# Four expert rows per step instead of two between dot products, GELU and TensorE

## The chip, the cores and the metric

The kernel runs on one core of a Trainium2 chip. The metric is the time on the device in microseconds (us). The kernel before takes 3326.72 us, the median of 3 runs (3323.98 to 3336.59).

A core has TensorE (PE: matrix multiplications into PSUM; its weight loads are listed as PEld), VectorE (DVE), ScalarE (ACT), GpSimd (POOL) and SyncE (SP). They run their instruction lists in parallel and meet at semaphores. Sixteen DMA engines move data between HBM and the on-chip SBUF.

## The reference

One layer of a trunk for 640 tokens (128 prompt, 512 latent; width 1024): three token mixers (HGRN2, Hyena, RWKV-7), merged by gates and projected, and then the part that the change touches, the retrieval of experts (PEER). For each block of 128 tokens `hb`:

```python
q = (hb @ p_wq).reshape(128, 8, 2, 64)
s1 = einsum('thd,nd->thn', q[:, :, 0], p_key1)
s2 = einsum('thd,nd->thn', q[:, :, 1], p_key2)
v1, i1 = top_k(s1, 16)
v2, i2 = top_k(s2, 16)
cand = (v1[..., :, None] + v2[..., None, :]).reshape(128, 8, 256)
sc, ci = top_k(cand, 16)
expert = take(i1, ci // 16) * 128 + take(i2, ci % 16)
gate = softmax(sc)
act = gelu(einsum('td,thkd->thk', hb, u_tab[expert]))
out = einsum('thk,thkd->td', gate * act, v_tab[expert])
```

Each token picks 8 x 16 = 128 experts out of 16384. For each it needs a row `u` (a dot product with the token) and a row `v` (added with the weight gate x gelu(dot)). Tables and arithmetic are float32. A final RMSNorm closes the trunk.

## The kernel before, in words

The program runs stage after stage: start, HGRN2, Hyena, RWKV-7 with the merge of the prompt tokens, and `peer_stage` (from about 1520 us on). Only `peer_stage` uses the constant that is changed.

There the 640 tokens are five chunks of 128 tokens, one token per partition (`NCH` = 5). A chunk has 128 slots (`SLOTS`), one expert of each token. A gather on GpSimd's queue (L2471) fetches for one slot the joined row (u, v), 8 KB, for all 128 partitions: 1 MB. The ring `rows` has 8 places (`RING`), so a chunk is 16 turns (`TURNS`) of 8 slots. Within a turn the slots are worked on in groups of `BATCH` = 2, `PER` = 4 groups per turn:

- VectorE waits for each row of the group and forms its dot product with the token (L2851, `tensor_tensor_reduce`, in the trace CUSTOM_DVE_ANT_0 and a short read of the accumulator). It then signals `dots_done` (L2855).
- ScalarE takes the GELU of the whole group (L2651, `act8`).
- VectorE multiplies it by the gates (L2861, `weight`), and signals `w_done`.
- ScalarE makes for each slot of the group a diagonal matrix of the weights (L2656, `diag`).
- TensorE waits for each slot's row and diagonal and adds diag x v to the sum in PSUM (L2576, two `matmul` calls, four instructions in the trace), and signals `v_used`.
- GpSimd waits for `v_used` of that slot and issues the gather of the same ring place for the next turn (L2469 to L2471).

Between turns the engines have other work, placed by hand. VectorE routes the tokens of the next chunk (top-16 and the experts' numbers, L2762 to L2819), dealt out by `ROUTING` and `share`: in chunk 0 over parts of its turns, in chunk 1 over turns 0 to 14, in chunks 2 and 3 over turns 1 to 14, in chunk 4 none. It also adds residuals and scales the result of the chunk before. TensorE does in chunk 0, after each turn, the projections of the latent tokens (`AFTER`: four `branch` tiles, two `out` tiles or two `q` tiles, L2522, L2530, L2544), whose weights SyncE loads. In chunk 0 slots 2 and 6 of each turn (`BY_VECTOR`) are added by VectorE itself (L2869), after the product of their group, and not by TensorE. At the end of a chunk ScalarE copies the sum from PSUM (L2667, `take_y`), which waits for the chunk's last matmul, and then takes the softmax of the next chunk's gates (L2644) and goes on with its turns. Chunk 4 runs in hardware loops (`Fori`), one pass per turn.

Of the kernel before, what the change touches and what calls it, by code (L numbers as in the profile page):

```python
# [102 lines left out]
def bc(ap, shape):  # L103
    return ap.broadcast_to(shape)
# [2233 lines left out]

RING = 8
TURNS = SLOTS // RING  # L2340
BATCH = 2
PER = RING // BATCH


def peer_stage(nc, K, A, x3, h_tok0, keys):


    with ExitStack() as ctx:
# [76 lines left out]
        with nc.Block() as block:  # L2425
# [208 lines left out]
            def _(act):  # L2634
# [11 lines left out]
                def turn(c, i, first=False):  # L2646
                    g = i + c * TURNS
                    for b in range(PER):
                        o = slice(b * BATCH, (b + 1) * BATCH)
                        act.wait_ge(dots_done, g * PER + (b + 1))  # L2650
# [108 lines left out]
            def _(dve):  # L2759
# [25 lines left out]
                def rows_of(c, hs):  # L2785
                    if c >= 3:
                        dve.wait_ge(w_done, (c - 2) * TURNS * (RING // BATCH))
                    nc.vector.tensor_tensor(gate[:, c % 3, hs], best[:, hs], bc(best[:, hs, 0:1], shape(hs)[:3]),
# [53 lines left out]
                def turn(c, i, part=None):  # L2842
# [3 lines left out]
                    for b in range(PER):  # L2846
                        q = g * PER + b
                        o = slice(b * BATCH, (b + 1) * BATCH)
                        for r in range(o.start, o.stop):
# [3 lines left out]
                                                           accum_out=dot8[:, r:r + 1]).then_inc(u_used, 1)  # L2853
                        dve.wait_ge(u_used, (q + 1) * BATCH)
                        dve.sem_inc(dots_done, 1)  # L2855
# [3 lines left out]
                        if part != 0:  # L2859
                            dve.wait_ge(diag_done, (q - 1) * BATCH)  # L2860
                        nc.vector.tensor_tensor(weight[:, o], act8[:, o],  # L2861
# [286 lines left out]
```

## Time and profile before

| | |
|---|---|
| median of 3 runs | 3326.72 us (3323.98 to 3336.59) |
| the profiled execution | 3326.72 us |
| its span | 3324.9 us |
| TensorE busy | 2788.3 us (84%) |
| VectorE busy | 1886.5 us (57%) |
| ScalarE busy | 790.3 us (24%) |
| GpSimd busy | 855.0 us (26%) |
| gathers (queue q0) | 671.13 MB, 49.6% of 16 engines' span |
| all DMA | 801.73 MB, mean 241 GB/s |
| L2576 on TensorE | 2432 instructions, 1174.5 us, 637 ns each |
| L2851 on VectorE | 640 dots, 774.2 us, 1225 ns each |
| L2651 on ScalarE | 320 GELUs, 65.0 us, 203 ns each |
| L2656 on ScalarE | 640 diagonals, 222.1 us |

Busy time is the sum of the instructions' durations on one engine. It does not say what the end waits for: the chain of waits does, and the windows of a stretch tell which engine is full there. A number in square brackets at the end of a timeline row is the idle time of the engine before the instruction, with what ended it. The granted clock is TensorE's, as a share of its full rate.

### The profile page before, as it was taken

The numbers are of one execution on the slowest core, as the hardware profiler recorded it, in microseconds if no ns is written. First come the engines' busy times: TensorE is split into PE (matmuls) and PEld (weight loads), VectorE is DVE, ScalarE is ACT, GpSimd is POOL, SyncE is SP. The second block draws the span as 40 slices with busy tenths as digits, with TensorE's granted clock in tenths as the row PEclk, the third lists the DMA queues.
The fourth block names the chain that finished last, engine by engine and source line by source line (L and its number), as shares of the span: only waits on it lengthen the run. The fifth ranks groups of instructions, "written<-read, shape, count | busy, mean of one in ns | idle before, by whom it ended". The sixth has DMA issues, their size and how long they took to land.

```text
span 3324.9 us, 44012 instructions
## 1 busy us (share of the span) xinstructions
PE 2788.3 (84%) x15826; PEld 1586.0 (48%) x15826; DVE 1886.5 (57%) x4200; ACT 790.3 (24%) x1700; POOL 855.0 (26%) x812
## 2 busy tenths in 40 slices
PE   6989989898999999888898967777777777877776
PEld 4756665676666666665343423333333333323322
DVE  1018977544333333235777578786776577665554
ACT  2113333014222222132123122222212221222122
POOL 0000000000000000001333444445444544455552
PEclk8999997999999999799999988889898999899999
DMA  5202230211111111066898999999999999999997
GB/s 200 63 36 86 99 107 15 95 51 48 33 33 33 33 33 36 12 229 247 341 358 344 360 378 387 403 380 416 379 413 408 421 387 411 409 421 413 420 420 288
DMA packets 139461, 801.73 MB, mean 241 GB/s; under 512 B 15543, under 2 KB 26551, under 8 KB 53912
## 3 DMA queue, kind: packets, MB, share of 16 engines
q0 software_dynamic: 92160, 671.13, 49.6%
q1 hardware_dynamic: 47128, 128.24, 11.3%
q8 instruction: 116, 1.90, 0.2%
q14 instruction: 57, 0.47, 0.0%
HBM read 785.42 MB, written 13.89 MB: 240 GB/s over the span
## 4 chain that ended last, share of the span: by engine, by line
DMA 20%; PE 13%; DVE 10%; issue 6%; POOL 3%; ACT 2%; POOLq 0%; DVEq 0%; ACTq 0%; SPq 0%; PEldq 0%
DMA pr_rows<-in_p_uv,pr_now 18%; PE pr_psy L2576 9%; DVE pr_rows L2851 4%; POOL pr_rows L2471 3%; PE pr_pss L2544 2%; DMA pr_mg<-gate_scratch 1%; PE pr_pss L2522 1%; PE pr_pss L2530 1%; DVE pr_top_i L2770 1%; DMA pr_w<-in_w_branch 1%; ACT pr_diag L2656 1%; DVE pr_top L2767 1%; ACT pr_act L2651 1%; DVE pr_weight L2861 0%; DVE pr_best_i L2770 0%
## 5 line engine op out<-in xcount | busy, mean ns | idle before, releaser
L2576 PE MATMUL pr_psy<-pr_rows,pr_diag 128*128 128x512 f32 x2432 | 1174.5, 637 | 348.6 <-ACT pr_diag L2656 343.9
L2471 POOL DMA_INDIRECT pr_rows<-in_p_uv,pr_now x640 | 761.0, 1189 | 938.1 <-PE pr_psy L2576 824.8
L2576 PEld LDWEIGHTS pr_psy<-pr_rows,pr_diag 128*128 128x128 f32 x2432 | 479.3, 203 | 1034.3 <-issue 656.7
L2851 DVE CUSTOM_DVE_ANT_0 pr_rows<-pr_rows,h_tok 128x1024 f32<-128x1024 f32 x384 | 465.5, 1225 | 257.3 <-DMA pr_rows<-in_p_uv,pr_now 255.3
L2851 DVE CUSTOM_DVE_ANT_0 pr_rows<-pr_rows,pr_part 128x1024 f32<-128x1024 f32 x256 | 308.7, 1224 | 124.4 <-DMA pr_rows<-in_p_uv,pr_now 121.7
L1858 POOL TENSOR_TENSOR yT<-rw_sys,rw_bmask 128x128 f32<-128x128 f32 x40 | 18.1, 453 | 1311.5 <-DVE rw_sys L1957 1311.5
L2651 ACT ACTIVATE pr_act<-pr_dot 128x2 f32<-128x2 f32 x320 | 65.0, 203 | 1110.3 <-DVEq L2855 1110.2
L1363 PE MATMUL rw_gate_ps<-hT,rw_gate_w 128*128 128x320 f32 x768 | 268.7, 472 | 2.8 <-ACT rw_gate L1352 2.8
L2656 ACT ACTIVATE pr_diag<-con,pr_weight 128x128 f32<-128x128 f32 x640 | 222.1, 394 | 107.5 <-DVE pr_weight L2861 104.8
L1363 PEld LDWEIGHTS rw_gate_ps<-hT,rw_gate_w 128*128 128x128 f32 x768 | 133.3, 194 | 58.4 <-issue 16.8
L423 PE MATMUL hg_ps<-hT,hg_w 128*128 128x320 f32 x512 | 140.5, 438 | 13.7 <-DMA hg_w<-in_w_in 13.7
L2861 DVE TENSOR_TENSOR pr_weight<-pr_act,pr_gate 128x2 f32<-128x2 f32 x320 | 51.8, 162 | 154.8 <-ACT pr_act L2651 154.6
L423 PE MATMUL rw_ps<-hT,rw_w 128*128 128x320 f32 x480 | 131.7, 438 | 6.8 <-DMA rw_w<-in_w_in 6.8
L423 PEld LDWEIGHTS hg_ps<-hT,hg_w 128*128 128x128 f32 x512 | 98.7, 193 | 55.2 <-DMA hg_w<-in_w_in 13.9
L423 PEld LDWEIGHTS rw_ps<-hT,rw_w 128*128 128x128 f32 x480 | 92.4, 193 | 46.0 <-DMA rw_w<-in_w_in 7.2
L1796 ACT ACTIVATE yT<-rw_ring 128x320 f32<-128x320 f32 (+1 forms) x144 | 61.7, 435 | 215.4 <-PE rw_ring L1668 160.6
L608 PE MATMUL hg_psy<-hT,hg_hy_w 128*128 128x320 f32 x320 | 98.6, 451 | 12.1 <-ACT yT L569 7.4
L2522 PE MATMUL pr_pss<-yT,pr_w 128*128 128x512 f32 x192 | 89.1, 624 | 21.2 <-DMA pr_w<-in_w_branch 21.2
L501 DVE COPY hg_i<-hg_psi 128x512 f32<-128x512 f32 x5 | 3.5, 692 | 177.8 <-PE hg_psi L481 177.8
L1668 PEld LDWEIGHTS rw_ring<-yT 64*64 64x64 f32 x2880 | 89.6, 135 | 16.9 <-issue 12.3
L1668 PE MATMUL rw_ring<-yT 64*64 64x64 f32 x2880 | 97.2, 220 | 0.1
L1957 DVE TENSOR_TENSOR rw_sys<-rw_ring,rw_mask 128x576 f32<-128x576 f32 x80 | 56.9, 753 | 56.0 <-PE rw_ring L1652 56.0
(432 smaller groups left out, 3311.4 us busy)
## 6 DMA issues: line engine op xcount, KB each, us to landing
hg_ada_w<-in_w_ada SPq DMA_DIRECT2D x16, 1024.0 KB, 5.1
rw_gate_w<-in_w_in SPq DMA_DIRECT2D x24, 512.0 KB, 4.2
pr_rows<-in_p_uv,pr_now POOLq DMA_INDIRECT x640, 11.9
st_ada_w<-in_w_ada SPq DMA_DIRECT2D x4, 2048.0 KB, 17.6
hg_w<-in_w_in SPq DMA_DIRECT2D x16, 512.0 KB, 3.6
rw_w<-in_w_in SPq DMA_DIRECT2D x15, 512.0 KB, 3.7
gate_scratch<-rw_gate SPq DMA_DIRECT2D x24, 320.0 KB, 4.2
mg_w<-in_w_branch SPq DMA_DIRECT2D x12, 512.0 KB, 8.7
```

What stands on the lines that cost most here:

```text
L423: last = nc.tensor.matmul(self.ps[:, i % self.BANKS, c, 0:HALF], self.w[:, i % self.RING, k], self.K.hT[:, k, c * HALF:(c + 1) * HALF], st ...
L608: last = nc.tensor.matmul(ps_y[:, 0:HALF], hy_w[:, i % 2, k], K.hT[:, k, c * HALF:(c + 1) * HALF], start=(k == 0), stop=(k == KD - 1))
L1363: last = nc.tensor.matmul(gate_ps[:, c, 0:HALF], gate_w[:, i % 2, k], K.hT[:, k, c * HALF:(c + 1) * HALF], start=(k == 0), stop=(k == KD - 1))
L1668: last = nc.tensor.matmul(out[hp, c], l[hp, c], r[hp, c], start=True, stop=True)
L1796: use.read(nc.scalar.activation(dst[rows], chunks(key, t)[rows], ACT.Copy), key)
L2471: nc.gpsimd.indirect_dma_start(out=rows[:, r].rearrange("p u d -> p (u d)"), out_offset=None, in_=A["p_uv"], in_offset=bass.IndirectOffset ...
L2522: last = nc.tensor.matmul(tile(what, i), wpair(i // 2)[:, i % 2, k], K.yT[b][:, k, LP:T], start=(k == 0), stop=(k == KW - 1))
L2544: last = nc.tensor.matmul(tile(what, i), w[:, (PAIRS + KD + i) % RINGW, k], hs_[:, k], start=(k == 0), stop=(k == KD - 1))
L2576: last = nc.tensor.matmul(ps_y[:, c % 2, a], diag[:, r], rows[:, r, 1, a * 512:(a + 1) * 512], start=(first and r == 0), stop=False, skip_ ...
L2651: nc.scalar.activation(act8[:, o], dot8[:, o], ACT.Gelu_apprx_tanh).then_inc(gelu_done, 1)
L2656: nc.scalar.activation(diag[:, r], K.ident, ACT.Copy, scale=weight[:, r:r + 1]).then_inc(diag_done, 1)
L2851: nc.vector.tensor_tensor_reduce(out=rows[:, r, 0], in0=rows[:, r, 0], in1=h_tok[c % 2], scale=1.0, scalar=0.0, op0=ALU.mult, op1=ALU.add, ...
```

## The change

One constant goes from 2 to 4. `PER` follows from it and becomes 2. All loops over groups (`turn` of ScalarE and of VectorE), the widths of the GELU and of the gate product, and the counts that the semaphore waits compare against are written in these two names.

```diff
 RING = 8
 TURNS = SLOTS // RING
-BATCH = 2
+BATCH = 4
 PER = RING // BATCH
```

VectorE, the loop over the turns of chunk 4. The rows with `pr_rows,pr_dot` are the dot product of one slot, those with `pr_dot 128x1` read its accumulator, and `pr_weight` is the gate product. Before:

```order
L2851 ISA pr_rows,pr_dot<-pr_rows,h_tok 128x1024
L2851 ISA pr_dot 128x1
L2851 ISA pr_rows,pr_dot<-pr_rows,h_tok 128x1024
L2851 ISA pr_dot 128x1
L2854 ISA
L2860 ISA
L2861 ISA
L2861 TENSOR_TENSOR pr_weight<-pr_act,pr_gate 128x2
```

Now:

```order
L2851 ISA pr_rows,pr_dot<-pr_rows,h_tok 128x1024
L2851 ISA pr_dot 128x1
L2851 ISA pr_rows,pr_dot<-pr_rows,h_tok 128x1024
L2851 ISA pr_dot 128x1
L2851 ISA pr_rows,pr_dot<-pr_rows,h_tok 128x1024
L2851 ISA pr_dot 128x1
L2851 ISA pr_rows,pr_dot<-pr_rows,h_tok 128x1024
L2851 ISA pr_dot 128x1
L2854 ISA
L2860 ISA
L2861 ISA
L2861 TENSOR_TENSOR pr_weight<-pr_act,pr_gate 128x4
```

The product of the first two slots has moved behind the dot products of two more, and it is four wide.

ScalarE in the first turn of chunk 0, from the softmax (L2644) to the `Tanh` that opens gates (L2678); `pr_act` is the GELU and `pr_diag` the diagonals. Before:

```order
L2644 ACTIVATE pr_gate<-pr_gate 128x32
L2651 ACT_TABLE_LOAD
L2651 ACTIVATE pr_act<-pr_dot 128x2
L2656 ACTIVATE pr_diag<-con,pr_weight 128x128 x2
L2651 ACTIVATE pr_act<-pr_dot 128x2
L2656 ACTIVATE pr_diag<-con,pr_weight 128x128 x2
L2651 ACTIVATE pr_act<-pr_dot 128x2
L2656 ACTIVATE pr_diag<-con,pr_weight 128x128 x2
L2651 ACTIVATE pr_act<-pr_dot 128x2
L2656 ACTIVATE pr_diag<-con,pr_weight 128x128 x2
L2678 ACTIVATE pr_mg<-pr_mg 128x512 x4
```

Now:

```order
L2644 ACTIVATE pr_gate<-pr_gate 128x32
L2651 ACT_TABLE_LOAD
L2651 ACTIVATE pr_act<-pr_dot 128x4
L2656 ACTIVATE pr_diag<-con,pr_weight 128x128 x4
L2651 ACTIVATE pr_act<-pr_dot 128x4
L2656 ACTIVATE pr_diag<-con,pr_weight 128x128 x4
L2678 ACTIVATE pr_mg<-pr_mg 128x512 x4
```

One GELU now stands ahead of four diagonals. The lists of TensorE, GpSimd and SyncE are the same as before.

## Rows read from the trace of the kernel before

**Rows 1.** The expert stage by token chunk: start:end, length, each engine's busy time and count, granted clock, DMA share, GB/s.

```profile
1542.00:1978.00 436.00, 374.58 (x853) 162.06 (x851) 298.09 (x650) 97.86 (x250) 158.66 (x151) 0.93 0.90 355
1978.00:2321.00 343.00, 261.95 (x579) 111.73 (x579) 267.98 (x725) 86.81 (x220) 158.44 (x147) 0.89 0.98 397
2321.00:2653.00 332.00, 255.16 (x576) 107.23 (x575) 224.34 (x545) 77.96 (x211) 154.45 (x144) 0.92 0.99 405
2653.00:2985.00 332.00, 254.31 (x577) 107.21 (x577) 224.19 (x545) 78.97 (x213) 161.13 (x145) 0.93 1.00 407
2985.00:3307.00 322.00, 242.58 (x536) 96.68 (x536) 170.68 (x335) 74.63 (x208) 164.62 (x136) 0.98 0.98 406
```

**Rows 2.** The chain that ended last, one turn of the last chunk: start, length, what.

```profile
3066.36 12.60 DMA pr_rows<-in_p_uv,pr_now
...
3080.93 0.41 ACT pr_diag L2656
3081.39 2.00 PE pr_psy L2576 x4
...
3084.18 0.96 POOL pr_rows L2471
...
3086.32 12.61 DMA pr_rows<-in_p_uv,pr_now
```

**Rows 3.** Issue to landing of the gathers into pr_rows, all 640.

```profile
DMA to landing us min/median/max: 5.5/11.9/21.4
```

**Rows 4.** Timeline of two turns of chunk 1: start, length, engine, instruction, count, idle before.

```profile
2003.52 1.22 DVE L2851 CUSTOM_DVE_ANT_0 pr_rows<-pr_rows,pr_part 128x1024 f32<-128x1024 f32 x1
2004.67 1.22 DVE L2851 CUSTOM_DVE_ANT_0 pr_rows<-pr_rows,pr_part 128x1024 f32<-128x1024 f32 x1
...
2006.42 1.23 DVE L2851 CUSTOM_DVE_ANT_0 pr_rows<-pr_rows,pr_part 128x1024 f32<-128x1024 f32 x1
...
2007.06 16.23 PE L2576 MATMUL pr_psy<-pr_rows,pr_diag 128*128 128x512 f32 x32 [7.33 <-ACT pr_diag L2656]
...
2011.62 0.96 POOL L2471 DMA_INDIRECT pr_rows<-in_p_uv,pr_now  x1 [9.94 <-PE pr_psy L2576]
...
2038.30 0.21 DVE L2788 TENSOR_TENSOR pr_gate<-pr_best 128x48 f32<-128x48 f32 x1
...
2045.30 1.22 DVE L2851 CUSTOM_DVE_ANT_0 pr_rows<-pr_rows,pr_part 128x1024 f32<-128x1024 f32 x1
```

**Rows 5.** Timeline of one turn of chunk 0, TensorE and GpSimd.

```profile
1744.60 10.46 PE L2576 MATMUL pr_psy<-pr_rows,pr_diag 128*128 128x512 f32 x24
1754.90 13.90 PE L2530 MATMUL pr_pss<-pr_hs,pr_w 128*128 128x512 f32 x32
...
1758.24 1.58 POOL L2471 DMA_INDIRECT pr_rows<-in_p_uv,pr_now  x1 [0.31 <-issue]
```

**Rows 6.** Issue to landing of the gather issued at 1758.24.

```profile
DMA to landing us min/median/max: 16.4/16.4/16.4
```

**Rows 7.** Timeline, TensorE after idle times of two lengths (last number).

```profile
2355.78 8.80 PE L2576 MATMUL pr_psy<-pr_rows,pr_diag 128*128 128x512 f32 x16 [2.87 <-ACT pr_diag L2656]
...
2723.09 10.57 PE L2576 MATMUL pr_psy<-pr_rows,pr_diag 128*128 128x512 f32 x24 [2.87 <-ACT pr_diag L2656]
...
3056.45 3.70 PE L2576 MATMUL pr_psy<-pr_rows,pr_diag 128*128 128x512 f32 x8 [1.19 <-ACT pr_diag L2656]
```

**Rows 8.** Timeline where chunk 3 ends and chunk 4 begins.

```profile
2980.05 3.70 PE L2576 MATMUL pr_psy<-pr_rows,pr_diag 128*128 128x512 f32 x8 [1.28 <-ACT pr_diag L2656]
...
2987.84 0.20 ACT L2651 ACTIVATE pr_act<-pr_dot 128x2 f32<-128x2 f32 x1
...
2988.96 11.22 PE L2576 MATMUL pr_psy<-pr_rows,pr_diag 128*128 128x512 f32 x19 [2.91 <-ACT pr_diag L2656]
```

**Rows 9.** Timeline, TensorE's last gathered rows.

```profile
3303.24 3.70 PE L2576 MATMUL pr_psy<-pr_rows,pr_diag 128*128 128x512 f32 x8 [1.26 <-ACT pr_diag L2656]
```

**Rows 10.** The page's costliest groups, the gate product.

```profile
L2861 DVE TENSOR_TENSOR pr_weight<-pr_act,pr_gate 128x2 f32<-128x2 f32 x320 | 51.8, 162 | 154.8 <-ACT pr_act L2651 154.6
```

## The prediction, made before the changed kernel was run

> **What bounds the kernel now.** I read the page first, for where the time lies. Only `peer_stage`, from about 1520 us to the end, uses `BATCH`; the 1520 us before it cannot change. Then the windows by token chunk [rows 1]. Chunk 4 is nearly pure gathering: the DMA engines are busy 0.98 of the time and VectorE about half. Chunks 1 to 3 also keep DMA at 0.98 to 1.00, but move 397 to 407 GB/s, since now and then the queue runs dry. Chunk 0 has a DMA share of 0.90 and TensorE busy 375 of 436 us.
>
> The chain of waits shows the loop [rows 2]. A gather issued at 3066.36 lands 12.6 us later at 3078.96. Its dot product, GELU, gate product and diagonal follow, and TensorE starts at 3081.39, 2.43 us after landing. Its slot partner is free 2.0 us later; the partner's gather is issued at 3084.18, its own at 3086.32. So a turn takes 3086.32 - 3066.36 = 19.96 us, 2.49 us per slot: eight transfers of 1 MB back to back. With the queue empty a gather lands in 5.5 us [rows 3]; here it takes 12.6, so about 7 us of each wait is only queueing. That is the slack of the ring: a slot can be handed back up to some 7 us later before a DMA engine idles.
>
> **The change, part by part.** It moves one thing: dots, GELU, product and diagonals are made for four slots at a time. TensorE's and GpSimd's instructions stay as they are. What goes: 160 of the 320 GELU calls on ScalarE and of the 320 gate products on VectorE. Today VectorE stands 154.6 us in total for GELU and spends 51.8 us on products [rows 10]. When rows lie ready, two dots start 1.15 us apart and a pair takes 2006.42 - 2003.52 = 2.90 us, 0.60 more than two dots [rows 4]. Removing 160 pauses frees 160 x 0.60 = 96 us of VectorE. In chunk 4 all of it lies under VectorE's wait for DMA and is worth nothing. What comes in: the first slot of four waits for two more slots: 2 x 2.49 = 5.0 us when they arrive one by one, 2 x 1.15 = 2.3 us when they have all landed. The four-wide instructions are not in the trace; at two elements they cost 0.20 and 0.16 us, so I take the same, and at worst twice.
>
> *Chunk 4, and the quiet turns of 2 and 3.* The first slot of a pair is handed back 3084.18 - 3076.5 = 7.7 us after it lands (its landing is 2.49 us ahead of 3078.96). With four it is 12.7 us. Of the 19.96 us period 7.3 remain; 5.5 are needed; 1.8 us of slack are left, and more for the other three slots, since TensorE frees them at 1.72 us each while they land at 2.49. So DMA stays full, barely. Against it stands TensorE's clock. Four slots are 16 matmuls, about 7.05 us (two thirds of 24 in 10.57), in a period of 9.97, so TensorE will idle 2.9 us between bursts instead of 1.2. After 2.87 us of idling it once ran on at full rate, and once needed 8.80 us for 16 matmuls, 1.75 more [rows 7], at the lower level, 1.2 GHz, at first. Of nine pauses of 2.4 to 3.0 us in the stage six ended so, and all above 3.0. That would use the slack up to 0.05 us, and a GpSimd issue that takes 1.58 us [rows 5] where others take 0.96 [rows 2] costs another 0.6. A slow burst leaves 1.2 us of idling and the next is fast, so at most every other burst pays: 15 x 0.6 = 9 us for chunk 4 at most, nothing at least. I take 3, nearer the lower end.
>
> The Trainium skill, Perfetto Trace Analysis, section Matmul Optimizations, wants matmuls back to back in batches, as the engine scales with its use; by it longer bursts would help. The trace disagrees for this place: with bursts of eight matmuls and 1.19 us between them each eight already take 3.70 us [rows 7], so there is nothing to gain, and by that rule the sum would not fall.
>
> *The end.* After the last landing TensorE has to work off four slots, not two. Two take 3.70 us [rows 9], so +3.4 us. Nothing hides it.
>
> *Chunk ends.* ScalarE's next softmax, its table loads and the first GELU of a chunk stand behind the copy that waits for the last matmul of the chunk before. There TensorE finished at 2983.75, the GELU ran at 2987.84 and TensorE resumed at 2988.96 [rows 8]. The finish moves by 3.4 us and all behind it too. At this place DMA already ran dry for a moment (share 0.98 in an otherwise full chunk), so it is exposed: 3 ends (into chunks 2, 3, 4) x 3.4 = 10 us. If the ring still covers it, 3.
>
> *Chunk 1.* VectorE puts 7 to 9 us of routing between turns; all eight rows have landed when it returns. From the first dot at 2003.52 to TensorE is 3.54 us, to the first new gather 8.10 us (2011.62); eight transfers later the next turn's last product ends, at 2038.30, 34.8 us after the start; then 7.0 us of routing, and the turn after starts at 2045.30 [rows 4]. Two turns cost 34.8 + B, B being the routing. Four slots add 2.3 us to the first link, and this chain does not get the 1.2 us per turn that VectorE saves, since its last rows come one by one. That is +1.15 us per turn. Today it gives (34.8 + 7.0)/2 = 20.9 beside 343/16 = 21.4 measured [rows 1]. For 13 turns: +15 us. Bounds: 4, if half of it finds slack, and 17.
>
> *Chunks 2 and 3.* VectorE is busy 224 us against 171 in chunk 4, so B is 53/14 = 3.8 us. Before: (34.8 + 3.8)/2 = 19.3, under the 19.96 of the DMA. After: 20.45, above it by 0.5 us, 14 turns, two chunks: 14 us. These turns vary, so I take 8; bounds 0 and 14.
>
> *Chunk 0.* Eight of its 16 turns look like rows 5: eight slots (six of them on TensorE) in 10.3 us, then 13.9 us of projection matmuls, 24.0 in all. The last row of a turn, issued at 1758.24, lands 16.4 us later at 1774.6 [rows 5, 6]. With pairs it is needed last. With fours, slot 4 waits for it too: TensorE wants slot 4 at 1768.6 + 3 x 1.72 = 1773.8 and gets it at 1774.6 + 2.43 = 1777.0, a wait of 3.2. The late turn gives the next one that much, so half on average: 8 x 1.6 = 13 us. In three more turns TensorE waits for the first diagonal after routing: 3 x 2.3 = 7. Sum 20; bounds 8 and 32.
>
> **The sum.** 3 + 3 + 10 + 15 + 8 + 20 = 59 us. The profiled execution took 3326.72 us around a span of 3324.9; that is also the median of the runs. Forecast: 3326.7 + 59 = 3386 us.
>
> **Rivals.**
> *A, VectorE's relief decides (faster).* Where VectorE paces the stage, each turn is 1.2 us shorter. Chunk 1 is the candidate: VectorE is busy 268 of 343 us there [rows 1]. If VectorE alone sets its 16 turns and four of chunk 0, 20 x 1.2 = 24 us go, less 3 at the end: about 3306. A turn by VectorE alone is 4 x 2.90 + B, and it passes (34.8 + B)/2 only once B is over 11.6; the row shows 7.0, and chunk 1 moves 397 GB/s. The Trainium skill, VectorE: DVE Perf Modes, section on the trn2 errata, says that each SBUF instruction pays a fixed latency, so fewer, wider ones are cheaper; the trace agrees (0.16 us for two elements), and it would lead here. Chance 0.06.
> *B, the queue hides it.* The 7 us of queueing swallow all delays but those of the ends: 3 + 10, or only 3: 3330 to 3343. For it: DMA shares of 0.98 to 1.00 in four chunks. Against: 397 to 407 GB/s there, and chunk 0. Chance 0.14.
> *C, the clock stays low.* Bursts start at 1.2 GHz nearly everywhere and all parts go to their upper bounds: 6 more in chunk 4, 6 more in 2 and 3, 14 more in 0 and 1, or 85 in all: 3412. For it: six of nine. Against: it must not heal after a slow burst, though the idle time then shrinks. Chance 0.20.
>
> **How the numbers follow.** The forecast has 0.60. The lower bounds add up to 18 (3 end, 3 chunk ends, 4 chunk 1, 8 chunk 0): 3345. The upper ones to 87 (9 chunk 4, 5 end with a slow clock, 10, 17, 14, 32), and if the four-wide GELU and product cost twice, 0.36 us in some 30 exposed turns are 11 more: 3425. It includes C and leaves out A and nearly all of B, together 0.2, so it is the range. What a measurement can tell is 0.5%, 16.6 us: faster means under 3310, slower over 3343. Faster: 0.05, from A. Same: 0.11, from B and a weak A. Slower: 0.84.
>
> **What would show it.** In the profile after: 160 GELU calls and products; chunk 4 with periods of 20 us and DMA still near 1.0, TensorE idle 2.9 us before bursts of 16 matmuls; the median landing time down from 11.9 towards 8 us, as the queue is shorter; chunk 1 at 22.5 us per turn; in chunk 0 TensorE waiting some 3 us for a diagonal in the middle of a turn, and the chunk 20 us longer; 16 matmuls after the last dot. The prediction is wrong if chunk 1 gets shorter (A), if chunk 0 and 1 keep their lengths (B), or if chunk 4's period exceeds 20.5 us (C).

## The result, and the profile after

The changed kernel takes 3443.47 us (median of 4 runs, 3436.62 to 3451.21), the kernel before 3331.65 in the same comparison (4 runs, 3323.98 to 3339.36): a ratio of 1.0319 with a 95% interval of 1.0289 to 1.0349. It is slower by 112 us where 59 were predicted, and lies outside the range of 3345 to 3425.

The stage by token chunk, the columns as in [rows 1]:

```profile
1546.00:1992.00 446.00, 376.03 (x850) 162.62 (x850) 294.73 (x620) 87.81 (x218) 157.08 (x151) 0.92 0.89 350
1992.00:2357.00 365.00, 268.73 (x579) 113.69 (x577) 263.32 (x692) 75.66 (x186) 155.18 (x145) 0.87 0.95 371
2357.00:2711.80 354.80, 266.43 (x578) 112.56 (x576) 219.48 (x515) 68.72 (x179) 155.48 (x145) 0.88 0.96 381
2711.80:3063.00 351.20, 263.90 (x571) 112.18 (x572) 215.67 (x507) 68.71 (x179) 151.91 (x142) 0.88 0.95 376
3063.00:3417.60 354.60, 266.64 (x543) 110.63 (x541) 167.08 (x305) 65.85 (x178) 141.62 (x138) 0.88 0.94 372
```

Every chunk is longer. DMA, which was full in chunks 1 to 4 at up to 407 GB/s, now moves 371 to 381 GB/s, and TensorE's mean clock fell in chunk 4 from 0.98 to 0.88. VectorE is busy 3 to 9 us less in each chunk, and no chunk is shorter for it. Measured from the first gather and between the five copies of the sum (L2667), the chunks took:

| chunk | 0 | 1 | 2 | 3 | 4 |
|---|---|---|---|---|---|
| before | 435.5 | 341.3 | 332.6 | 331.6 | 323.2 |
| after | 446.8 | 364.7 | 354.2 | 354.0 | 351.8 |
| difference | 11.3 | 23.4 | 21.6 | 22.4 | 28.6 |

The differences add up to 107 us; the stage also began 3.2 us later. These lengths, and those below, come from one profiled run of each kernel. Where kernels do the same work in a chunk, they show how far such a length can be trusted. With pairs (three traces) chunks 1, 2 and 3 spread over 2.0, 1.1 and 1.9 us. With fours (four traces in chunk 1, three in chunks 2 and 3) they spread over 7.2, 3.1 and 2.6 us: 357.5 to 364.7 in chunk 1, of which 364.7 is the longest. Nearly all of the miss is in chunks 2 to 4: 73 us where some 24 had been put (3 for quiet turns, 8, 3 for the end, 10 for the chunk ends).

The page's costliest groups:

```profile
L2576 PE MATMUL pr_psy<-pr_rows,pr_diag 128*128 128x512 f32 x2432 | 1228.5, 664 | 405.1 <-ACT pr_diag L2656 404.3
L2861 DVE TENSOR_TENSOR pr_weight<-pr_act,pr_gate 128x4 f32<-128x4 f32 x160 | 26.2, 164 | 89.3 <-ACT pr_act L2651 89.1
```

Issue to landing of the gathers. This trace has a landing for only 240 of the 640, those into places 4, 5 and 6 of the ring:

```profile
DMA to landing us min/median/max: 5.7/10.1/19.6
```

The same matmuls are busy 54 us longer (637 ns each became 664: the lower clock). The product is four wide at 164 ns where two wide it took 162 [rows 10]; VectorE stands 89 us for the GELU where it stood 155. The median landing of the same three places was 12.2 us before, so it fell by 2.1 us; the 11.9 of [rows 3] is over all eight places and can't be set beside 10.1.

One turn of chunk 4, in the timeline (the loop to set beside [rows 2]):

```profile
3161.01 9.09 PE L2576 MATMUL pr_psy<-pr_rows,pr_diag 128*128 128x512 f32 x16 [5.50 <-ACT pr_diag L2656]
...
3165.60 0.96 POOL L2471 DMA_INDIRECT pr_rows<-in_p_uv,pr_now  x1 [7.43 <-PE pr_psy L2576]
...
3170.93 7.13 PE L2576 MATMUL pr_psy<-pr_rows,pr_diag 128*128 128x512 f32 x16 [0.83 <-ACT pr_diag L2656]
...
3173.53 1.23 DVE L2851 CUSTOM_DVE_ANT_0 pr_rows<-pr_rows,h_tok 128x1024 f32<-128x1024 f32 x1 [3.16 <-DMA pr_rows<-in_p_uv,pr_now]
...
3183.53 9.78 PE L2576 MATMUL pr_psy<-pr_rows,pr_diag 128*128 128x512 f32 x16 [5.47 <-ACT pr_diag L2656]
```

Read it from the top. A burst is what TensorE adds between two waits. TensorE has idled 5.50 us and does 16 matmuls in 9.09 us instead of 7.13. Its first slot is free so late that GpSimd issues the gather 4.59 us after the burst's start; before, it was 2.79 us (3081.39 to 3084.18). This gather's row reaches VectorE at 3173.53, 5.1 us after the row ahead of it, where rows come every 2.49 us. So 2.6 us are lost in this turn, TensorE idles 5.47 us again, and the next burst is slow again: 3183.53 - 3161.01 = 22.5 us, the old 19.96 and 2.6 more. This turn is one of the longer ones: from first dot to first dot the turns of chunk 4 take 19.9 to 24.4 us, 21.9 on average, where the kernel before has 20.2. The hole in the transfers, in windows of 1 us:

```profile
3167.00:3168.00 1.00, 1.00 (x4) 0.51 (x3) 0.16 (x2) 0.00 (x0) 0.52 (x1) 1.00 0.86 188
3168.00:3169.00 1.00, 1.00 (x3) 0.38 (x2) 0.57 (x1) 0.00 (x0) 0.42 (x1) 1.00 0.67 279
...
3171.00:3172.00 1.00, 1.00 (x3) 0.52 (x4) 0.00 (x0) 0.76 (x3) 0.85 (x1) 1.00 0.44 156
```

The last two columns are the DMA share and GB/s; over the whole chunk they were 0.98 and 406 before [rows 1].

### The profile page after: what moved, and what is told of

It reads as the page before. It is cut to its first block, busy times and chain, and to the rows that moved or that the text cites. A ratio compares the mean times of both kernels' runs of the same rounds, so it can differ in the third digit from the quotient of the medians.

```text
span 3435.8 us, 42996 instructions
## 1 busy us (share of the span) xinstructions
PE 2843.8 (83%) x15826; PEld 1613.8 (47%) x15826; DVE 1862.2 (54%) x4040; ACT 741.0 (22%) x1540; POOL 819.2 (24%) x812
## 4 chain that ended last, share of the span: by engine, by line
DMA 21%; PE 14%; issue 7%; DVE 6%; POOL 5%; ACT 2%; POOLq 0%; DVEq 0%; ACTq 0%; SPq 0%; PEldq 0%
DMA pr_rows<-in_p_uv,pr_now 19%; PE pr_psy L2576 10%; POOL pr_rows L2471 5%; DVE pr_rows L2851 3%; PE pr_pss L2544 1%; PE pr_pss L2522 1%; DMA pr_w<-in_w_branch 1%; PE pr_pss L2530 1%; ACT pr_diag L2656 1%; DMA pr_mg<-gate_scratch 1%; ACT pr_act L2651 0%; DVE pr_weight L2861 0%; DVE pr_best_i L2770 0%; DVE pr_top_i L2770 0%; DVE pr_best L2767 0%
## 5 line engine op out<-in xcount | busy, mean ns | idle before, releaser
L2576 PE MATMUL pr_psy<-pr_rows,pr_diag 128*128 128x512 f32 x2432 | 1228.5, 664 | 405.1 <-ACT pr_diag L2656 404.3
L2576 PEld LDWEIGHTS pr_psy<-pr_rows,pr_diag 128*128 128x128 f32 x2432 | 506.2, 213 | 1118.1 <-issue 751.8
L2471 POOL DMA_INDIRECT pr_rows<-in_p_uv,pr_now x640 | 732.9, 1145 | 1087.0 <-PE pr_psy L2576 957.5
L2651 ACT ACTIVATE pr_act<-pr_dot 128x4 f32<-128x4 f32 x160 | 32.8, 205 | 1289.2 <-DVEq L2855 1289.1
L2656 ACT ACTIVATE pr_diag<-con,pr_weight 128x128 f32<-128x128 f32 x640 | 204.6, 390 | 58.4 <-DVE pr_weight L2861 57.1
L423 PE MATMUL hg_ps<-hT,hg_w 128*128 128x320 f32 x512 | 140.4, 438 | 13.7 <-DMA hg_w<-in_w_in 13.7
L2522 PE MATMUL pr_pss<-yT,pr_w 128*128 128x512 f32 x192 | 91.4, 636 | 23.0 <-DMA pr_w<-in_w_branch 21.9
L1352 ACT ACTIVATE rw_gate<-rw_gate_ps 128x640 f32<-128x640 f32 x24 | 16.9, 705 | 280.7 <-PE rw_gate_ps L1363 280.7
## 6 DMA issues: line engine op xcount, KB each, us to landing
pr_rows<-in_p_uv,pr_now POOLq DMA_INDIRECT x640, 10.1
```

Source lines behind the costliest of these rows:

```text
L423: last = nc.tensor.matmul(self.ps[:, i % self.BANKS, c, 0:HALF], self.w[:, i % self.RING, k], self.K.hT[:, k, c * HALF:(c + 1) * HALF], st ...
L2471: nc.gpsimd.indirect_dma_start(out=rows[:, r].rearrange("p u d -> p (u d)"), out_offset=None, in_=A["p_uv"], in_offset=bass.IndirectOffset ...
L2522: last = nc.tensor.matmul(tile(what, i), wpair(i // 2)[:, i % 2, k], K.yT[b][:, k, LP:T], start=(k == 0), stop=(k == KW - 1))
L2576: last = nc.tensor.matmul(ps_y[:, c % 2, a], diag[:, r], rows[:, r, 1, a * 512:(a + 1) * 512], start=(first and r == 0), stop=False, skip_ ...
L2656: nc.scalar.activation(diag[:, r], K.ident, ACT.Copy, scale=weight[:, r:r + 1]).then_inc(diag_done, 1)
```

## The experiments

To vary the groups by chunk, the code was written with a tuple of sizes per chunk in place of `BATCH`; waits and widths follow from it, and the line numbers shift (L2576 is L2585, L2471 is L2480). The kernel before and `fill2`, which do the same work in chunks 0 to 3, differ there by up to 2 us.

**1. Groups of four in the last chunk only.**

```diff
-BATCH = 2
+GROUPS = [(2, 2, 2, 2)] * 4 + [(4, 4)]
```

> Groups of four in chunk 4 only, pairs in chunks 0 to 3. With fours everywhere chunk 4 takes 354.6 us instead of 322, and chunks 0 to 3 together some 77 us more than with pairs. If each chunk pays for itself, this kernel costs 33 us more than the one before (about 3360 us) and chunk 4 shows turns of 22 us with a slow first burst in each. If the loss in chunk 4 is handed down from the chunks before it (a ring that arrives half dry), it stays under 3345.

Measured: 3369.06 us, ratio 1.0103 (1.0056 to 1.0149). The chunks took 441.5, 339.7, 332.6, 333.4 and 351.9 us: the last is as long as in the changed kernel, the others are as before. So chunk 4 loses its time by itself, and nothing is handed down to it from the chunks before.

**2. and 3. Keep TensorE awake in the last chunk.** Extra matmuls of four instructions behind slots 3 and 7 (their result is unused), once with groups of four everywhere (`fill4`) and once with pairs (`fill2`), as a control. Both also have a wait of TensorE ahead of chunk 4, so that the matmuls' PSUM bank is free; it is not in the lines shown.

```diff
                         last.then_inc(v_used, 2 if c == 0 and r - 1 in BY_VECTOR else 1)
+                        if c == 4 and r in (3, 7):
+                            for _ in range(2):
+                                nc.tensor.matmul(tiles[:, 0], K.ident, w[:, 0, 0:4].rearrange("p k n -> p (k n)"),
+                                                 start=True, stop=True)
```

> Groups of four everywhere, and in chunk 4 alone two extra 128x512 matmuls into an unused PSUM bank behind each group of four slots (1.7 us of work; the result is not used), after the slots have been released. They only shorten TensorE's idle time. Theory C (clock): each turn's first burst starts at 1.2 GHz after 5.3 us of idling, frees its slots 1.7 us late, and this alone keeps DMA dry 2.3 us per turn. Then chunk 4 goes from 354.6 back to 322 to 330 us, and the kernel 25 to 32 us below the one with fours. Theory L (latency): a gather into a queue that is nearly empty needs about 8 us to land, not 5.5, because the ones right behind it share the engines; 12.7 + 8 is more than the 20 us of a turn, and the slow clock only follows from the gap. Then TensorE's rate is up but chunk 4 stays over 340 us.

> Control: the kernel before with the same extra matmuls in chunk 4 (behind slots 3 and 7 of each turn; their result is not used). Pairs leave TensorE 1.2 us idle, so the filler makes it late by about 0.5 us twice a turn; the ring has 7 us of slack. Both theories: within 0.3% of before, chunk 4 at 322 us plus at most 5.

Measured: `fill4` 3430.59 us, ratio 1.0299 (1.0255 to 1.0342), last chunk 344.8 us; `fill2` 3330.96 us, ratio 1.0004 (0.9979 to 1.0029), last chunk 322.0. The extra matmuls cost nothing by themselves and give back 7 of 29 us. In `fill4` 7 of the 32 bursts of chunk 4 were still slow (8.7 to 10.0 us), so this was no clean test of the clock.

**4. Three extra matmuls instead of two** (`range(3)`, six instructions).

> As fill4 with three extra matmuls instead of two behind each group of four in chunk 4 (2.6 us of a pause of 2.9; their result is not used). With two of them many bursts still began at 1.2 GHz (8.83 us for 16 matmuls against 7.13), and only where two warm ones followed each other did the groups come every 9.9 us; chunk 4 took 344.8 us against 351.8. Theory C (clock decides): with three nearly all bursts are warm and chunk 4 takes 322 to 330 us. Theory L (a gather needs 7.8 us, not 5.5, with its followers behind it, so 12.7 + 7.8 = 20.5 us per turn at full clock): bursts are warm, but chunk 4 takes 332 to 340 us.

Measured: 3424.69 us, ratio 1.0277 (1.0247 to 1.0308), last chunk 342.0 us. Its timeline, where L2590 are the extra matmuls and L2865 the dot products:

```profile
3254.00 7.13 PE L2585 MATMUL pr_psy<-pr_rows,pr_diag 128*128 128x512 f32 x16 [0.31 <-ACT pr_diag L2671]
...
3256.79 1.88 POOL L2480 DMA_INDIRECT pr_rows<-in_p_uv,pr_now  x1 [3.10 <-PE pr_psy L2585]
...
3260.97 2.74 PE L2590 MATMUL pr_pss<-pr_w,con 128*128 128x512 f32 x6
...
3264.07 7.13 PE L2585 MATMUL pr_psy<-pr_rows,pr_diag 128*128 128x512 f32 x16 [0.37 <-ACT pr_diag L2671]
...
3265.69 1.23 DVE L2865 CUSTOM_DVE_ANT_0 pr_rows<-pr_rows,h_tok 128x1024 f32<-128x1024 f32 x1 [2.18 <-DMA pr_rows<-in_p_uv,pr_now]
...
3275.72 8.83 PE L2585 MATMUL pr_psy<-pr_rows,pr_diag 128*128 128x512 f32 x16 [1.94 <-ACT pr_diag L2671]
```

The gather issued at 3256.79:

```profile
DMA to landing us min/median/max: 8.9/8.9/8.9
```

Of the 32 bursts of chunk 4, 29 now take 7.0 to 7.13 us, the gather is issued 2.79 us after the burst's start (3254.00 to 3256.79), and still the chunk is 18.8 us longer than before. The gather's row lands 8.9 us after its issue and 4.1 us after the row ahead. So the clock is worth 10 of the 28.6 us, the end 3.4, and some 15 come from something else. (Run 11 repeats chunk 4 and took 337.9 us, so by that trace the clock is worth 14 and the rest is 11.) Theory L had the right direction, but 342.0 lies above its 332 to 340. What is left is a matter of how early a gather is issued: two other transfers are in flight here, and the row comes later than the 5.5 us that I had allowed.

The traces of all thirteen kernels, those of the runs below among them, show how early is early enough. Take every gather of chunks 1 to 4 whose landing and whose predecessor's landing are in the trace, and call it late when it lands more than 0.3 us behind the pace of 2.49 us. Of those issued 5.5 us or more before the landing of the row ahead, 121 of 4859 were late; of those issued 3.5 to 5.0 us before it, 382 of 589. So a gather that is to keep the pace wants some 5.5 + 2.5 = 8 us from issue to landing. In chunk 4 the first gather of a turn was issued 8.7 us or more before the row ahead lands with pairs and 5.3 or more with threes (but for one turn of each, with 4.2), and 2.3 to 4.6 with fours. With the extra matmuls of this run it was 4.6 to 6.2 in thirteen of sixteen turns, and the fifth gather's 4.7 to 4.9 in nine.

**5. to 7. Other group sizes: eight of one, (3, 3, 2), one of eight.**

```diff
-BATCH = 2
+GROUPS = [(1,) * 8] * 5      # ones
+GROUPS = [(3, 3, 2)] * 5     # threes
+GROUPS = [(8,)] * 5          # eight
```

> Groups of one: GELU, product and diagonal for every single slot. A slot is handed back at once: the end saves 1.85 us, each chunk end about as much. VectorE pays 0.6 us for each of 320 more pauses, 2.4 us per turn; with 7 us of routing its turn in chunk 1 is 8 x 1.75 + 7 = 21 us, near what it is now. If holding slots is what costs in the routing turns too (release chain), chunks 1 to 3 do not get longer, and the kernel is at 3315 to 3330. If VectorE's time is what paces chunk 1, it gets 10 to 20 us longer: 3335 to 3345.

> Groups of 3, 3 and 2 everywhere. The first slot of three is handed back 7.7 + 2.5 = 10.2 us after it lands, which leaves 9.8 of the 20 us, 2 us more than the 7.8 that theory L asks for. TensorE idles 7.5 - 5.2 = 2.3 us between groups of three, where some bursts turn slow (1.75 us). Theory L: slots come back in time even then, so chunk 4 stays at 322 to 327 us; with 1.15 us more in the release chain chunk 1 gets 8 us longer; in all 3340 to 3355. If the loss grows steadily with the group (half of the 29 us in chunk 4), chunk 4 takes 335 us or more and the kernel 3375 or more.

> One group of eight per turn. The last landing of a turn is followed by 5.2 us to the first new gather, its landing, and seven more at 2.5 us: with 5.5 us for the landing of the first (the smallest value of the trace) and 1.7 for the slow clock a turn takes 30.0 us; with 7.8 it takes 32.2 us. Chunk 4: 480 to 490 us or 515 to 525 us; the second gather lands 2.5 us after the first by the simple model, and 3.9 by theory L. The kernel is near 4000 us in both.

Measured: `ones` 3351.42 us, ratio 1.0057 (1.0034 to 1.0080), chunks 450.1, 343.9, 329.2, 331.3, 322.5; `threes` 3343.93 us, ratio 1.0029 (1.0011 to 1.0047), chunks 433.0, 344.9, 337.2, 337.4, 324.1; `eight` 4130.95 us, ratio 1.2389 (1.2345 to 1.2432), chunks 547.2, 504.1, 501.0, 502.1 and 505.6.

`threes` came out as theory L had it in chunk 4 (322 to 327) and in all (3340 to 3355). `ones` fits neither of its branches (3315 to 3330, 3335 to 3345): chunk 0 is 15 us longer, for which no run shows the cause, and chunks 2 to 4 are up to 3 us shorter. In `eight` the last chunk lies between its two branches (480 to 490, 515 to 525).

TensorE in `threes`, chunk 4:

```profile
3155.97 8.85 PE L2585 MATMUL pr_psy<-pr_rows,pr_diag 128*128 128x512 f32 x20 [2.01 <-ACT pr_diag L2665]
3168.50 7.11 PE L2585 MATMUL pr_psy<-pr_rows,pr_diag 128*128 128x512 f32 x12 [3.67 <-ACT pr_diag L2665]
3175.94 8.85 PE L2585 MATMUL pr_psy<-pr_rows,pr_diag 128*128 128x512 f32 x20 [0.32 <-ACT pr_diag L2665]
```

In this turn its 12 matmuls take 7.11 us, where they take 5.42 at full rate; in other turns the 20 take 10.55 instead of 8.85, and the mean clock of the chunk is 0.91 where it was 0.98. Yet a turn is 3175.94 - 3155.97 = 19.97 us and the chunk only 0.9 us longer. A slow clock alone cost next to nothing here, where the ring has time in hand. Chunks 2 and 3 are less clean: with threes they took 4.6 and 5.8 us more than before. In `eight` the ring runs empty each turn; two gathers that follow it, and what each took to land:

```profile
3283.20 0.96 POOL L2480 DMA_INDIRECT pr_rows<-in_p_uv,pr_now  x1 [14.28 <-PE pr_psy L2585]
3284.90 0.94 POOL L2480 DMA_INDIRECT pr_rows<-in_p_uv,pr_now  x1 [0.74 <-PE pr_psy L2585]
```

They landed after 5.6 and 7.9 us; the same pair a turn earlier, issued at 3252.27 and 3253.98, after 5.5 and 7.7. The answer on the latter:

```profile
DMA to landing us min/median/max: 7.7/7.7/7.7
```

5.5 us is what the first transfer into an empty queue needs. The second lands 3.9 us after it and the later ones every 2.5: in these turns a refill costs some 1.4 us once, and the second gather, issued 1.7 us behind the first, takes 7.8 us. That agrees with the 8 us counted above.

**8. The first and the last slot alone: (1, 3, 3, 1).**

```diff
+GROUPS = [(1, 3, 3, 1)] * 5
```

> Groups of 1, 3, 3 and 1: as many pauses of VectorE as with pairs, but the first slot of a turn is handed back 1.15 us earlier and only one slot is left behind the last landing. If the release chain paces the routing turns (theory of the prediction), chunk 1 gets 13 x 0.6 = 8 us shorter, the chunk ends and the end 1.7 us each: 10 to 16 us less than the kernel before. If holding the slots of a group of three costs as much as that (cold bursts, gathers issued late), no change or slower.

Measured: 3330.61 us, ratio 0.9994 (0.9979 to 1.0009), chunks 436.1, 337.6, 330.9, 333.4, 323.0. Chunk 1 is 3.7 us shorter than before, where 8 were expected (other kernels with pairs took 339.4 and 339.7, so 2 us of it may be chance); the shorter last group made no chunk from 2 on measurably shorter. This was meant as a kernel that beats both; it does not.

**9. and 10. One group of four per turn, first or last.**

```diff
+GROUPS = [(4, 2, 2)] * 5     # four_two_two
+GROUPS = [(2, 2, 4)] * 5     # two_two_four
```

> Groups of 4, 2 and 2. Release chain (prediction): in the routing turns the first slot of a turn is handed back 2.3 us later, so chunk 1 gets the full 15 to 20 us longer that fours cost there, chunks 2 and 3 likewise most of their 22. Chunk 0: only the turns that start late pay, +3 to +7 us; slots 4 to 7 come in pairs, so no wait in the middle of a turn. Chunk 4: one group of four per turn instead of two. Fours everywhere had one slow burst and one refill gap per turn; if one group of four is enough for that, chunk 4 is at 340 to 350 us less the 3.4 of the end; if both groups are needed, at 325 to 335. VectorE saves one pause a turn (0.6 us).

> Groups of 2, 2 and 4: the same number of groups, but the first slots of a turn are handed back as early as with pairs. Release chain: chunk 1 as with pairs (within 5 us of 341), although it has as many fours as the kernel with 4, 2, 2. If the number of held slots is what costs, and not which ones, chunk 1 is as long as there (355 or more). Chunk 0: slot 4 waits for slot 7 in the middle of the turn, so it should show the +13 us of the prediction for that, and a wait of TensorE of about 3 us there. Chunk 4: as in 4, 2, 2, and 3.4 us more at the end.

Measured: `four_two_two` 3424.81 us, ratio 1.0279 (1.0254 to 1.0303), chunks 437.4, 360.7, 355.1, 354.0, 354.9; `two_two_four` 3425.53 us, ratio 1.0308 (1.0259 to 1.0358), chunks 440.3, 353.6, 358.3, 355.7, 352.2. TensorE in `four_two_two`, chunk 4:

```profile
3159.40 15.53 PE L2585 MATMUL pr_psy<-pr_rows,pr_diag 128*128 128x512 f32 x32 [6.24 <-ACT pr_diag L2665]
3179.99 15.48 PE L2585 MATMUL pr_psy<-pr_rows,pr_diag 128*128 128x512 f32 x32 [5.05 <-ACT pr_diag L2665]
3202.18 16.32 PE L2585 MATMUL pr_psy<-pr_rows,pr_diag 128*128 128x512 f32 x32 [6.72 <-ACT pr_diag L2665]
```

One group of four costs in chunks 2 to 4 as much as two: TensorE does all eight slots in one burst and idles 5 to 7 us before the next. In chunk 1 the place may matter: with the first slots early it takes 353.6 us, with the first slots late 360.7. But kernels with the same groups of four differ there by as much (357.5 to 364.7), so this shows a direction at most.

Parts of these two expectations were missed. Chunk 4 of `four_two_two` was put at 347 us at most. Chunk 1 of `two_two_four` was put within 5 us of 341 by one theory and at 355 or more by the other, and lies between. Its chunk 0 was to grow by 13 us and is 4.8 longer than before, inside the 435.5 to 441.5 of kernels with pairs. Chunk 0 of `four_two_two` was to grow by 3 to 7 and grew by 1.9.

**11. Keep TensorE awake in chunks 2 and 3 too** (the extra matmuls of 4, there from turn 3 on, with one more wait of TensorE ahead of them in each chunk).

```diff
-                        if c == 4 and r in (3, 7):
+                        if (c == 4 or (c in (2, 3) and warm)) and r in (3, 7):
```

> Groups of four in all chunks, as in the changed kernel. In chunk 4, and in chunks 2 and 3 from turn 3 on, TensorE gets three extra matmuls (six instructions, 2.7 us, result unused) behind slots 3 and 7, so that it does not idle over 3 us and its bursts of 16 matmuls stay at 7.1 us. Chunks 2 and 3 took 354.2 and 354.0 us in the changed kernel and 332.6 and 331.6 before; chunk 4 with the same extra matmuls took 342.0 instead of 351.8. Theory 1, the low clock and the late refill of the ring share the loss there as in chunk 4: chunks 2 and 3 fall by some 8 us each, to about 346, and stay some 14 us above the kernel before; in all about 3408 us, ratio 1.022. Theory 2, in chunks 2 and 3 the low clock alone closes a loop (cold burst, late gathers, long idle time), since the changed kernel runs at 19.9 us per turn with idle times of 2.8 us at the end of chunk 2 once its bursts are warm: both chunks fall to 335 or less, in all about 3385 us. Theory 3, the clock has no part in chunks 2 and 3 (VectorE's routing and the longer way of the first slot set them): they stay at 354, in all 3425 us.

Measured: 3406.64 us, ratio 1.022 (1.0172 to 1.0267). Chunks 2, 3 and 4 took 347.0, 345.3 and 337.9 us; their windows:

```profile
2360.00:2707.00 347.00, 309.37 (x727) 134.09 (x728) 219.71 (x515) 68.72 (x179) 161.73 (x144) 0.96 0.98 390
2707.00:3052.30 345.30, 308.36 (x733) 133.46 (x732) 218.94 (x513) 68.76 (x180) 161.52 (x145) 0.97 0.97 391
3052.30:3390.20 337.90, 315.50 (x729) 135.35 (x728) 164.27 (x301) 65.82 (x178) 150.64 (x137) 0.99 0.96 385
```

The numbers are those of theory 1. With the clock back at 0.96 to 0.99, chunks 2 and 3 give back 7.2 and 8.7 us (up to 10 and 11 against the other traces with fours) and stay 14.4 and 13.7 above the kernel before; the last stays 14.7 above it, 3.4 of them the end. VectorE's load differs widely (219 us against 164) and the loss hardly, so in chunks 2 and 3 too what is left is probably the ring, and not the routing. No run took the routing away, so this is argued and not shown.

## Why the prediction was wrong, step by step

**The step that failed is a term of the ring's sum**, "7.3 remain; 5.5 are needed; 1.8 us of slack are left". The path of 12.7 us is right: it can be read again as 7.5 for three more landings, 2.4 to TensorE and 2.8 to the issue. But 5.5 us is the shortest of 640 landings [rows 3], and about what a refill of an empty queue takes (`eight`); a gather that has to follow others at 2.5 us needs some 8 us to be safe (the count under experiment 4), took 7.7 and 7.9 in `eight`, and came on time at 7.3 in one quiet stretch (below). With 7.8 the sums for the first slot order all sizes:

- pairs: 7.7 + 7.8 = 15.5 of 19.96;
- threes: 10.2 + 7.8 = 18.0, with a slow burst (1.8) 19.8: still covered, and measured 0.9 us;
- fours: 12.7 + 7.8 = 20.5, with a slow burst 22.3: measured 22.5 in the turn above, 21.9 on average.

In chunk 4 it is a threshold, not a slope: 0.9 us at three, 25 at four without the end. In chunks 2 and 3, with 5 at three and 22 at four, the step is less sharp. The sum is an estimate. It gives 0.5 us a turn with fast bursts (0.7 with 8 us for the landing), 8 to 11 us in chunk 4, where 11 and 15 were measured without the end. The slack of 1.8 us is thus a deficit of 0.5 to 0.7. The Trainium skill, DMA: Bandwidth & Descriptors, section Anatomy of one DMA, has a fixed part of about 2.0 us for each transfer on this path; with 2.49 us for the bytes an estimate by that page is 4.5 us for a lone gather. The trace has 5.5, and the ring needs the 7.8 or 8 above.

**TensorE's clock: right as a mechanism, wrong in its feedback.** I wrote that a slow burst leaves 1.2 us of idling, the next is fast, "so at most every other burst pays: 15 x 0.6 = 9 us". Every other burst does pay (9.09, then 7.13 after 0.83). But with no slack under it the slow burst delays its gathers by 1.8 us, the queue runs dry, TensorE then idles 3.8 to 5.6 us in most turns instead of 2.9, and the next first burst is slow again: a loop that feeds itself. It is part of the loss only: with the bursts kept fast, 11 to 15 us of chunk 4 stayed. The excess of chunk 4 without the end is 28.6 - 3.4 = 25.2 us over 15 turns, 1.7 per turn instead of the 0.2 that I took. Where the bursts are evenly spaced the kernel does run as predicted, with an idle time of 2.8 to 2.9 us. TensorE at the end of chunk 2:

```profile
2651.29 7.13 PE L2576 MATMUL pr_psy<-pr_rows,pr_diag 128*128 128x512 f32 x16 [3.42 <-ACT pr_diag L2656]
2661.55 7.13 PE L2576 MATMUL pr_psy<-pr_rows,pr_diag 128*128 128x512 f32 x16 [3.13 <-ACT pr_diag L2656]
2671.49 7.13 PE L2576 MATMUL pr_psy<-pr_rows,pr_diag 128*128 128x512 f32 x16 [2.81 <-ACT pr_diag L2656]
2681.46 7.13 PE L2576 MATMUL pr_psy<-pr_rows,pr_diag 128*128 128x512 f32 x16 [2.83 <-ACT pr_diag L2656]
2691.43 7.13 PE L2576 MATMUL pr_psy<-pr_rows,pr_diag 128*128 128x512 f32 x16 [2.85 <-ACT pr_diag L2656]
```

The first gather behind such a burst, into place 4 of the ring, issued at 2664.35 (the one at 2684.25 took the same):

```profile
DMA to landing us min/median/max: 7.3/7.3/7.3
```

Two bursts every 19.94 us and landings of 7.3: the ring holds with nothing in hand. That the first disturbance (a final sum, a chunk end, a slow issue) tips it into the other state is a reading, not shown by a run.

**Chunks 2 and 3 (8 us, with 3 for all quiet turns; measured 44).** The mechanism that I priced, VectorE's routing, is not what sets them: run 11 gives 16 us to the clock and leaves 14 in each, near the 11 of chunk 4, without routing and without the end, in the same run. This is the largest part of the miss. That it follows from the same mis-sized term is the likeliest reading; no run without routing was made.

**Chunk 1 (15; measured 23).** Direction and order are right, and part of the excess is chance: four traces with fours took 357.5, 358.2, 362.1 and 364.7 us, 20 more on average than three with pairs. One group of four at the end of the turn already costs 12 us (353.6 against 341.3), which is not the link that I priced. Late first slots, which is that link, add 7 (360.7 against 353.6), no more than the spread of like kernels; `threes` with +3.6 and (1, 3, 3, 1) with -3.7 fit its direction. A second group of four adds nothing that can be told from that spread. So the link is not shown to carry the 15, and how the 12 split into clock and refill was not tried.

**Chunk 0 (20, bounds 8 and 32; measured 11).** The mechanism is there, TensorE waiting for a diagonal in the middle of a turn:

```profile
1704.96 5.31 PE L2576 MATMUL pr_psy<-pr_rows,pr_diag 128*128 128x512 f32 x12
1712.49 5.39 PE L2576 MATMUL pr_psy<-pr_rows,pr_diag 128*128 128x512 f32 x12 [2.22 <-ACT pr_diag L2656]
```

The size is off: in the seven such turns that stand beside projections it waited 0.69, 2.22, 1.11, 0.80, 0.71, 0.36 and 0.74 us, 6.6 in all, where 13 were put. Four runs with fours in chunk 0 gave 446.1 to 449.5 us, those with pairs 435.5 to 441.5, so 10 us on average. `two_two_four`, which keeps the late slot 4, shows no cost beyond the spread, so how much of the 10 this wait carries stays open.

**The end (3.4)** is right: the last burst is 16 matmuls at 3410.30 in 7.13 us, against 3.70 [rows 9].

**Chunk ends (10).** Not borne out in the direction that was tried: one slot instead of two after the last dot shortened no chunk. Whether two more slots cost something there can't be told from the lengths.

**The rivals.** A falls: VectorE was relieved (the GELU wait fell from 155 to 89 us) and chunk 1 got longer. B falls. Its upper end was also added wrongly: 3 + 10 gives 3340, not 3343. C is right that the clock stays low, and its sign came (turns of 21.9 us in chunk 4, over 20.5), but the clock is 10 to 14 of 29 us in chunk 4 and 16 of 44 in 2 and 3, and the 85 us of C in all are still short of the 112. Its "six of nine" hangs on where one draws the line: from 2.36 to 3.0 us I find eleven pauses ahead of gathered rows, six with a slow burst behind them. The rule of the Trainium skill, Perfetto Trace Analysis, section Matmul Optimizations (matmuls back to back in batches), would have had longer bursts help; here bursts of 16 came with longer pauses and a slower clock (0.98 to 0.88 in chunk 4).

## What to carry to other kernels

Before a slot of a ring is held longer, add up its way round: hold time, plus the time a transfer needs to land *while it keeps the pace behind others*, and not the shortest landing of the trace. It can be read from the trace of before: take how long before the row ahead each gather was issued, and see below which lead they come late. In chunks 1 to 4 of that trace 15 of the 16 issued 3.5 to 4.5 us ahead were late, and none of the 26 issued 5 to 6 us ahead, so the 8 us stood there before the change. Where the sum comes within 2 us of the period, price the failure as a loop and not as one delay, since a late transfer lengthens the pause that slows TensorE's clock, which delays the next transfer. The cheap test is a run with one size between (here three): a cost that jumps from 1 to 25 us between two neighbouring sizes, as in chunk 4, is a threshold.

## What the runs showed of the hardware that was not expected

- A 1 MB gather into an empty queue landed in 5.5 and 5.6 us, the one issued 1.7 us behind it in 7.7 and 7.9 us, 3.9 us after the first, and the next ones every 2.5 us.
- At nearly the same lead the outcome differs: issued 4.8 us ahead of the previous landing (3256.79 in run 4) a gather landed 4.1 us after it, while one issued 4.7 us ahead (3246.78) came after 2.5. Over all traces 65% were late at leads of 3.5 to 5.0 us, 24% at 5.0 to 5.5 and 2% above. What decides at one lead was not found.
- Pauses of TensorE of 3.42 and 3.13 us were followed by bursts at full rate (2.4 GHz) at the end of chunk 2, and one of 3.72 in chunk 4 (3358.09), where in the trace of before every pause above 3.0 in the stage had a slow start behind it; in run 4 a burst after 1.94 us (3275.72) was slow. The length of the pause alone does not tell.
- A GELU over four elements takes 205 ns where two take 203, the product 164 against 162: the width is nearly free, and yet halving their number made no chunk shorter.
